# Hybrid encoder step on eight cores: weight scale and splits of the second group moved in the projection, and a reordered opening of the feed-forward

### What is the reference?

```python
n = rms_norm(x, norm_mix_g)                    # (tokens, 1024)
z = n @ w_in                                   # 1024 x 2304, cut into qa, ka, va, qd, kd, vd
a = window_attention(rope(qa), rope(ka), va, attn_sinks)   # 16 meta rows + window of 128
d = differential_attention(rope(qd), rope(kd), vd, lam)    # all rows seen so far
h = x + concat(a, d) @ w_out
m = rms_norm(h, norm_ffn_g)
h = h + (silu(m @ w_gate) * (m @ w_up)) @ w_down           # 1024 -> 2816 -> 1024
y = rms_norm(h, final_norm_g)
```

### What was edited?

In the projection, the load of V goes ahead of the cache rows and of the second tile of x; the second tile's normalisation and transposes go behind the start of the first splits. The second group's scale is made at the beginning of position 2, the splits of S and QA follow in position 2, those of QD begin in the halo. GpSimd's fills of the window buffers are made one position earlier, all but the rows of maxima, which have a function and a semaphore of their own. In the feed-forward, GpSimd's `down_lo` takes other places, VectorE's maxima of pairs 2 and 3 and the end of pair 1's scales are reordered, and ScalarE runs one silu on one element ahead of the feed-forward's inputs.

```diff
--- before.py
+++ after.py
@@ -367,7 +367,7 @@
         stored_s, stored_kv, vb_in = g.stored_s, g.stored_kv, s("wv_before_in")
         x_hi, x_lo, xk_ok, xk_out = s("cached_kv_hi"), s("cached_kv_lo"), s("cached_dkT"), s("cached_dkT_out")
         k2_in, k2_rows = g.k2_in, g.k2_rows
-        scale_init = s("scale_init")
+        scale_init, kw2_rows = s("scale_init"), s("window_max_rows")
         max_local, max_turned, max_diag, max_all, dve_step, scales_ok, wh_ok, wl_ok, lam_dot, lam_exp = (
             s(n) for n in ("max_local", "max_turned", "max_diagonal", "max_all", "dve_step", "scales", "w_hi", "w_lo",
                            "lam_dot", "lam_exp"))
@@ -455,9 +455,9 @@
                 sp.dma_start(g.ident[:, :], dram["ident"]).then_inc(ident_in, 16)
                 load_w("K")
                 sp.dma_start(GM[:, :], dram["norm_mix_g"]).then_inc(gain_in, 16)
+                load_w("V")
+                load_cache_rows(0)
                 load_x(1)
-                load_cache_rows(0)
-                load_w("V")
                 sp.dma_start(LV, dram["lambdas"].rearrange("a n d -> a (n d)").broadcast_to([P, 4 * HD])
                              .rearrange("p (n d) -> p n d", n=4)).then_inc(small_in, 16)
                 for name, T in (("value_mask", VM), ("halo_mask", HM)):
@@ -550,14 +550,13 @@
 
                 def window_initial(i):
 
-                    pool.wait_ge(wl_ok, KC * len(SLICES))
+                    pool.wait_ge(wl_ok, KC * (split_no["S"] + 1))
                     pool.wait_ge(rs_ok, i + 2)
                     v = nc.gpsimd
                     for n in range(2):
                         fill(v.memset(hole(PH, n), 0.0))
                         fill(v.memset(hole(PF, n), 0.0))
                     for n in range(NU):
-                        fill(v.memset(KW2[n][HD:HD + 2, :, :], MROW))
                         fill(v.memset(VB[n][:, :, :, :], 0.0))
                         fill(v.memset(VO[n][:, 0, :, HD:SVW], 1.0))
                         fill(v.memset(VO[n][:, 1, :, HD:SVW], 0.0))
@@ -568,6 +567,14 @@
                         last.then_inc(wz_ok, 1)
                         pool.wait_ge(wz_ok, 1 + (n.start > 0))
 
+                def window_max_rows(i):
+
+                    pool.wait_ge(wl_ok, KC * len(SLICES))
+                    pool.wait_ge(rs_ok, i + 2)
+                    for n in range(NU):
+                        nc.gpsimd.memset(KW2[n][HD:HD + 2, :, :], MROW).then_inc(kw2_rows, 1)
+                        pool.wait_ge(kw2_rows, n + 1)
+
                 rstd(0)
                 rstd(1)
                 pool.wait_ge(small_in, 16 * 4)
@@ -575,8 +582,10 @@
                 for i in range(NPOS):
                     if 0 < i < NPOS - 1:
                         rstd(i + 1)
+                    if kind(i) == "halo":
+                        window_initial(i)
                     if i and kind(i - 1) == "halo":
-                        window_initial(i)
+                        window_max_rows(i)
                     for c in slices_of(i):
                         if c in ROT_W:
                             rotary_add(i, c)
@@ -855,18 +864,19 @@
                 norm_lo(0)
                 scan("K", 0)
                 xT_lo_out(0)
-                norm_lo(1)
                 scan("K", 1)
-                xT_lo_out(1)
-                cached_max(0)
                 for h in range(2):
                     scan("V", h)
+                cached_max(0)
                 group_max(0)
                 group_max_turned(0)
                 weight_scale(0)
                 for k in range(KC):
                     weight_lo("K", k)
                     other_scales(0, k)
+                    if k == 5:
+                        norm_lo(1)
+                xT_lo_out(1)
                 for k in range(KC):
                     weight_lo("V", k)
                     if k == 3:
@@ -875,12 +885,18 @@
                     u1, u2, c = U_OF.get(i - 1), U_OF.get(i - 2), slices_of(i)
                     if i in CACHED_AT:
                         cached_lo(CACHED_AT.index(i))
+                    if i == 2:
+                        group_max_turned(1)
+                        weight_scale(1)
                     if 0 < i < NPOS - 1 and kind(i) != "halo":
                         norm_lo(i + 1)
+                    if i == 2:
+                        for k in range(KC):
+                            weight_lo("S", k)
+                            other_scales(1, k)
                     if kind(i) == "halo":
-                        for k in range(4):
-                            weight_lo("QA", k)
-                            other_scales(1, KC + k)
+                        for k in range(2):
+                            weight_lo("QD", k)
                     if u1 is not None:
                         keys_max_out(u1)
                     if u2 is not None:
@@ -888,16 +904,15 @@
                         p_lo(u2, 1)
                     if u1 is not None:
                         reduce_pair(u1, 0)
-                    if i == 2:
-                        group_max_turned(1)
                     if i and kind(i - 1) != "halo":
                         rotary(i, c[0])
                     if i == 2:
-                        weight_scale(1)
+                        for k in range(4):
+                            weight_lo("QA", k)
+                            other_scales(1, KC + k)
                         xT_lo_out(i + 1)
-                        for k in range(KC):
-                            weight_lo("S", k)
-                            other_scales(1, k)
+                        for k in range(4, KC):
+                            weight_lo("QA", k)
                     if i == 0:
                         for h in range(2):
                             scan("S", h)
@@ -905,11 +920,9 @@
                         scan("QD", 0)
                     if kind(i) == "halo":
                         xT_lo_out(i + 1)
-                        for k in range(4, KC):
-                            weight_lo("QA", k)
-                        for k in range(KC):
+                        for k in range(2, KC):
                             weight_lo("QD", k)
-                            if k == 3:
+                            if k == 5:
                                 rotary(i + 1, "S")
                     if "QA" in c:
                         rotary(i, "QA")
@@ -1035,6 +1048,7 @@
                     act.wait_ge(cr_in, 16 * 7)
                     act.wait_ge(scales_ok, 4)
                     act.wait_ge(wz_ok, 2)
+                    act.wait_ge(wl_ok, KC * len(SLICES))
                     nc.scalar.activation(KNC[:, :, 0:HD], CR[:, 0:KVS * HD].rearrange("p (h d) -> p h d", d=HD), ACT.Copy, scale=col(S_A1))
                     nc.scalar.activation(VB[0][:, 0, :, 0:HD], CR[:, KVS * HD:2 * KVS * HD].rearrange("p (h d) -> p h d", d=HD),
                                          ACT.Copy, scale=col(S_A1)).then_inc(kc_hi, 1)
@@ -1124,13 +1138,17 @@
                     nc.scalar.activation(weights(c, 0)[:, k, :], chunk(c, k), ACT.Copy,
                                          scale=GMS[GROUP[c]][:, k:k + 1]).then_inc(wh_ok, 1)
 
-                for i in range(2):
-                    squares(i)
-                    norm_hi(i)
-                    xT_hi_out(i)
+                squares(0)
+                norm_hi(0)
+                xT_hi_out(0)
+                squares(1)
                 for s_ in ("K", "V"):
                     for k in range(KC):
                         weight_hi(s_, k)
+                        if s_ == "K" and k == 3:
+                            norm_hi(1)
+                        if s_ == "K" and k == 7:
+                            xT_hi_out(1)
                 act.wait_ge(scales_ok, 2)
                 for i in range(NPOS):
                     u1, u2, c = U_OF.get(i - 1), U_OF.get(i - 2), slices_of(i)
@@ -1156,22 +1174,24 @@
                     if i in CACHED_AT:
                         cached_kT_out(CACHED_AT.index(i))
                     if i == 2:
+                        for k in range(KC):
+                            weight_hi("S", k)
+                        for k in range(4):
+                            weight_hi("QA", k)
                         key_hi(i)
                         xT_hi_out(i + 1)
                         squares(i + 2)
-                        for k in range(KC):
-                            weight_hi("S", k)
+                        for k in range(4, KC):
+                            weight_hi("QA", k)
                         norm_hi(i + 2)
                     if kind(i) == "halo":
                         for k in range(4):
-                            weight_hi("QA", k)
+                            weight_hi("QD", k)
                         xT_hi_out(i + 1)
                     if "S" in c:
                         values_out(i, "S")
                     if kind(i) == "halo":
                         for k in range(4, KC):
```

(51 more changed lines are left out.)

### What did one profiled run look like?

One profiled execution on the slowest core, in us unless ns is written; L12 is line 12 of the kernel. 1 busy time (PEld: TensorE's weight loads), 2 busy tenths in 40 slices (PEclk: granted clock), 3 DMA queues, 4 the chain that ended last, 5 costly groups with the idle time before them and its releaser, 6 DMA issues. The chain is left out here.

```text
span 761.5 us, 12710 instructions; the slowest of 8 cores (757.0 to 761.5 us)
## 1 busy us (share of the span) xinstructions
PE 618.1 (81%) x4946; PEld 424.8 (56%) x4946; DVE 526.1 (69%) x1098; ACT 415.2 (55%) x653; POOL 205.1 (27%) x234
## 2 busy tenths in 40 slices
PE   1297697989589999995788993695769898988995
PEld 0143344545245555543677783583547777777885
DVE  2897873656465444337578897877788989999534
ACT  3253754364576755533358884446666666666601
POOL 0011142211101112111134441023643444444420
PEclk9999989999899999996779997696969999999997
DMA  8944101020242131104110001917174545440001
GB/s 239 266 119 138 36 8 52 1 65 2 61 131 70 49 99 51 36 15 136 41 57 1 2 2 45 282 64 245 39 257 143 174 156 173 157 154 1 1 1 58
DMA packets 45941, 69.02 MB, mean 91 GB/s; under 512 B 4020, under 2 KB 33172, under 8 KB 45882
## 3 DMA queue, kind: packets, MB, share of 16 engines
q1 hardware_dynamic: 45882, 68.22, 29.1%
HBM read 62.70 MB, written 2.75 MB: 86 GB/s over the span
## 5 line engine op out<-in xcount | busy, mean ns | idle before, releaser
L1268 PE MATMUL z_ps<-w_in_hi_lo,normT_hi 128*128 128x512 f16 (+1 forms) x352 | 134.6, 382 | 11.7 <-issue 4.5
L1269 PE MATMUL z_ps<-w_in_hi_lo,normT_hi 128*128 128x512 f16 (+1 forms) x352 | 134.5, 382 | 0.0
L1270 PE MATMUL z_ps<-w_in_hi_lo,normT_lo 128*128 128x512 f16 (+1 forms) x352 | 133.9, 380 | 0.0
L2675 PE MATMUL gate_up_ps<-ffn_inT_hi,w_in_hi_lo 128*128 128x264 f16 x352 | 99.4, 282 | 2.4 <-DVE ffn_inT_lo L2314 1.5
L2676 PE MATMUL gate_up_ps<-ffn_inT_lo,w_in_hi_lo 128*128 128x264 f16 x352 | 99.7, 283 | 0.0
L2677 PE MATMUL gate_up_ps<-ffn_inT_hi,w_in_hi_lo 128*128 128x264 f16 x352 | 99.6, 283 | 0.0
L2231 POOL TENSOR_TENSOR w_in_hi_lo<-gate_up,w_in_hi_lo 128x512 f16<-128x512 f32 x31 | 35.1, 1161 | 113.5 <-ACT w_in_hi_lo L2526 113.5
L1268 PEld LDWEIGHTS z_ps<-w_in_hi_lo,normT_hi 128*128 128x128 f16 x352 | 35.5, 101 | 52.3 <-issue 12.6
L1270 PEld LDWEIGHTS z_ps<-w_in_hi_lo,normT_lo 128*128 128x128 f16 x352 | 35.6, 101 | 40.7 <-issue 3.6
L595 DVE SCALAR_TENSOR_TENSOR norm_hi_lo<-x_tile,row_stats,norm_hi_lo 128x1024 f16<-128x1024 f32 x18 | 23.1, 1284 | 50.4 <-ACT norm_hi_lo L972 50.4
L2411 DVE SCALAR_TENSOR_TENSOR residualT<-y_ps,pair_scales,residualT 128x264 f32<-128x264 f32 x88 | 42.8, 489 | 18.4 <-PE y_ps L2696 18.3
(11 more groups left out here) (358 smaller groups left out, 1709.9 us busy)
## 6 DMA issues: line engine op xcount, KB each, us to landing
x_tile<-in_x SPq DMA_DIRECT2D x18, 512.0 KB, 3.9
gate_up<-in_w_gate SPq DMA_DIRECT2D x8, 1024.0 KB, 8.6
gate_up<-in_w_up SPq DMA_DIRECT2D x8, 1024.0 KB, 11.6
down<-in_w_down SPq DMA_DIRECT2D x8, 1024.0 KB, 7.3
keys_values<-in_w_in SPq DMA_DIRECT2D x6, 1024.0 KB, 12.2
w_in_hi_lo<-in_w_out SPq DMA_DIRECT2D x4, 1024.0 KB, 9.5
w_out_hi_lo<-in_w_gate SPq DMA_DIRECT2D x3, 1024.0 KB, 6.1
w_out_hi_lo<-in_w_up SPq DMA_DIRECT2D x3, 1024.0 KB, 8.6
```

Source lines behind the costliest of these rows:

```text
L1268: nc.tensor.matmul(out, xh, wh, start=kc == 0, stop=False)
L1269: nc.tensor.matmul(out, xh, wl, start=False, stop=False)
L1270: last = nc.tensor.matmul(out, xl, wh, start=False, stop=kc == KC - 1)
L2675: nc.tensor.matmul(out, FH[x][:, k, c], nh, start=k == 0, stop=False)
```

### How long did it take before?

| | before |
|---|---|
| three runs, us | 761.51, 767.62, 798.9 (median 767.62) |
| the profiled execution: its own time / its span | 763.26 / 761.5 us |
| TensorE matmul busy | 618.1 us (81%) |
| VectorE busy | 526.1 us (69%) |
| ScalarE busy | 415.2 us (55%) |
| GpSimd busy | 205.1 us (27%) |
| mean granted clock of the slowest core | 0.917 |

### Did it help?

The edit saved 1.4% of the run time.

| | before | after |
|---|---|---|
| median of four runs, us | 764.63 | 752.3 |
| ratio of the times (95% interval) | | 0.9856 (0.9807 to 0.9905) |
| profiled execution: its own time / its span | 763.26 / 761.5 us | 752.42 / 750.6 us |
| spans of the eight cores | 757.0 to 761.5 us | 742.6 to 750.6 us |
| median of the cores' spans | 757.3 us | 744.9 us |

What follows compares the result with a forecast made beforehand. Two stretches were taken as bound by VectorE and ScalarE chains that keep TensorE waiting. 4 + 4 + 2 + 8 = 18 us, taken as 15 to 16, from 763 us gives 747 us, 8 times in 10 739 to 756.

Steps and rivals of the forecast that it cites:

- The opening: Projection's start: with V ahead of the cache rows, first scale some 6 us sooner, about 2 us paid back; 4 us.
- The second group: Projection: TensorE's 2.47 us diagonal wait goes almost whole, perhaps half of the 4.49 us before the post-halo tile; 4 us.
- GpSimd's fills: Projection: GpSimd's fills, moved a tile earlier, should free some 2 us more.
- The feed-forward: Low parts of down moved elsewhere end TensorE's 5.49 us exponent wait; with early silu and sooner diagonal, 8 us.
- The early silu and the diagonal: Feed-forward: early silu removes a function table load from the chain, diagonal comes about 1 us sooner; within the 8 us.
- From 18 us to 15 or 16: Whole sum cut, since GpSimd's low parts may stretch other small VectorE operations and waits may reappear.

### Why the prediction came near, and which of its steps failed

The measured time, 752.3 us, lies in the range given (739 to 756 us), above the 747 us named as the likeliest. The main cause of the gain is two order changes. With the second weight group's scale and splits alone made sooner, the kernel took 755.96 us (ratio 0.9871) and the median core was 4.4 us shorter; with VectorE's and ScalarE's new order in the feed-forward alone it took 754.85 us (0.9892), and the feed-forward with the output projection was 7.1 us shorter. The whole change shortened the median core by 12.4 us. The parts alone give 1.0 us (opening), 4.4 (second group), 0.2 (fills) and 8.0 (feed-forward), 13.6 in all against the 18 that I had added up; why the whole is 1.2 us less than its parts is not shown.

Point by point:

- **The opening, counted as 4 us: it gave 1.** This step failed. I had the first scale 6 us sooner with 2 us paid back. With the opening alone the scale came 4.0 us sooner (29.9 against 33.9 us), as VectorE's scans then waited for the loads (1.34 us for V's second half, 0.91 us for the cache rows in the kernel after). Some 3 us of that were gone by the first tile's end, where the second tile's normalisation and copy (1.28 and 0.69 us) now stand among the splits, so the first tile's values came 1.1 us sooner (50.0 against 51.1) and the cores ended 1.0 us sooner. VectorE was busy 19.9 of the 20 us from 40 to 60 us before the change: on an engine that is that full, moved work is not removed work.
- **The second group, counted as 4 us: it gave 4.4 to 4.9, but hardly by the two waits.** I had TensorE's wait for the diagonal go almost whole and that ahead of the tile after the halo by half. With the whole change the waits of 2.47 and 4.49 us became 0.89 and 2.72, while the one ahead of the halo's product grew from 0.68 to 3.56 us, because the copy of its transposed input now stands behind the splits: 7.64 us of waits became 7.17. With this part alone the two waits further on, of 0.74 and 1.10 us, fell to 0.2 us or less each as well, and over the same 270 matmuls TensorE was idle 3.1 us less; the other 2.5 us came from the same matmuls being 2.5 us shorter. The granted clock of that stretch rose from 0.91 to 0.93. So the sum was met by luck, for reasons that I had left out.
- **GpSimd's fills, counted as 2 us: nothing.** This step failed too. With the fills alone moved, the output projection began at 474.7 us against 474.5. ScalarE's wait of 4.76 us for them was real, but TensorE waited only 1.10 us behind it, and of what that gave the next tile took most back (123.4 us against 123.8 at the first window tile's values). I had counted a wait of an engine off the path.
- **The feed-forward, counted as 8 us: 7.6.** That VectorE's two tiny operations of 3.78 and 3.98 us, the integer fields and the exponents of pair 2, stall on GpSimd's low parts of down was right: with GpSimd's order alone changed they took 0.17 us each. But it is not needed for the gain. GpSimd's order alone gave 4.1 us, VectorE's and ScalarE's order alone 7.1, and the two together 7.6 to 8.0. Both remove TensorE's wait of 5.49 us for these exponents, one by keeping the low parts away from the exponents, the other by making the exponents before the low parts start; they do not add. Nor did that wait simply go: with GpSimd's order alone, TensorE's next wait for VectorE grew from 4.77 to 9.90 us. What got shorter is VectorE's chain. From pair 0's first activation to pair 3's took 63.7 us before and 57.8 after, in the median of the cores. That TensorE's granted clock rose there from 0.87 to 0.94 is not the reason: with the feed-forward's part alone, a core at 0.79 took 57.9 us for it, its matmuls 52.3 us in place of 46.4.
- **The early silu and the diagonal** were named as part of it. The first activation of pair 0 came 0.8 us sooner from the output projection's start. The table load (1.28 us) did leave the first silu's chain, which then ended at 525.70 us; but VectorE was in its two maxima until about 527.5 us, so the silu's result waited for VectorE, where before VectorE had sat idle 4.01 us for the silu. How much either would be worth alone was not tried.
- **From 18 us to 15 or 16, for stalls that may return.** They did, 3.06 us at pair 3's scale, but they cost little: from pair 2's first activation to pair 3's took 19.4 us after and 18.7 before, so at most some 0.7 us, and with VectorE's and ScalarE's order alone, where pair 2's scale stalled for 2.91 us, the end came 0.5 us later than with the whole change. So the deduction of 2 to 3 us was right by luck: it made up for part of the 5 us that the opening and the fills did not give.
- **Median core against slowest core.** The cores gained 12.4 us in the median and the kernel some 11, as their spans spread over 8.0 us after and 4.5 us before. From the turn of the second group's maxima to TensorE's wait ahead of the first window tile's key transposes, core 3 had a clock of 0.93 and took 52.4 us, core 4, the slowest, had 0.87 and took 54.4. TensorE was idle for 8.6 us on both, so these 2.0 us lie in its clock and not in the order.

The stall has a plain reading in the traces of four kernels (before, after, and with either half of the feed-forward's change alone): the integer fields, the exponents and the scale step's maximum, where they start while GpSimd runs a subtraction, end when that subtraction ends, to within some 0.05 us. The Trainium skill, GPSIMD Engine Reference, section Specifications, lists GpSimd's SBUF interfaces as shared with VectorE, with contention for VectorE instructions in a 2-port performance mode or with two SBUF inputs. The trace agrees for the maximum of two single columns (0.16 us alone, up to 3.06 us beside a low part), which has two SBUF inputs, and for the large maxima (2.27 us beside GpSimd's subtractions, 2.28 us with GpSimd idle), which have one. The operations of 3.78 and 3.98 us also have one SBUF input each; in which mode they ran no run here shows. The Trainium skill, ScalarE: Activation LUTs, section What ACT_TABLE_LOAD costs, gives about 1283 ns for the load and about 1380 ns for a drain. The trace agrees on the load, 1.28 us, and not on the drain: the instruction before the load ended 0.02 us ahead of it and the silu started 0.02 us behind it.

### What carries over to other kernels?

Before crediting two edits with one wait each, ask whether they remove the same wait: keeping a slow neighbour away and being done before it comes are two ways to the same 5 us. A wait counts only on the engine that sets the end, and work moved into a full engine can cost there most of what it saved elsewhere (3 of 4 us here). A wait that is gone may stand again a little further on, so compare the idle time over the same instructions, and not the one wait. To see whether an engine's clock or its order sets the length of a stretch, compare cores that had different clocks in it. When the order of small VectorE operations can be chosen, put them where GpSimd is not in the middle of a long instruction, or let GpSimd's instruction be short: a stall is as long as what is left of it.

### What did the runs show of the hardware?

- In the kernel before, a VectorE operation on three values per partition took 3.98 us where it takes 0.17 us, and ended at 553.12 us, with GpSimd's low part, which ended at 553.10. Beside GpSimd's shorter subtractions of 1.13 us each the same operation took 1.08 us.
- Not every VectorE operation is held: in the kernel after, a maximum over 2048 values took 2.27 us while GpSimd subtracted, and a copy out of PSUM took 0.15 us at 553.87 us, in the middle of a low part (553.02 to 557.09 us).
- Where TensorE was idle 3.1 us less, its matmuls were shorter as well: 270 matmuls took 43.81 us of busy time in place of 46.33, with 6.8 us at the lower clock level (1.2 GHz) in place of 10.2.
- In the feed-forward's opening a lower clock cost no time: a core at a granted clock of 0.79 took 57.9 us for the stretch for which a core at 0.94 took 57.8. TensorE's matmuls took 52.3 us of it there, and 46.4 at 0.94.
